# Hybrid decoder block on Trainium2: attention by 512 tokens and one key head, table casts in other places, and the second norm scaled by ScalarE

**Trace summary.** The page is one execution under the profiler, slowest core; times in us unless marked ns, Lnnn a source line. Parts: engine busy times, 40 slices in busy tenths (PEclk is TensorE's granted clock), DMA queues, the critical chain, the costliest instruction groups (busy, mean ns, idle before and its releaser), DMA issues.

```text
span 3688.1 us, 51492 instructions; the slowest of 8 cores (3658.8 to 3688.1 us)
## 1 busy us (share of the span) xinstructions
PE 2742.3 (74%) x14758; PEld 1361.4 (37%) x14992; DVE 2429.9 (66%) x6029; ACT 1147.3 (31%) x1792; POOL 480.1 (13%) x446
## 2 busy tenths in 40 slices
PE   2424955455485644437888899999989999999998
PEld 1311421222232433323433444444444444444444
DVE  6665335444511478986999899999989888533333
ACT  4411234444411333331333333333323333311111
POOL 3321020000021111120111102110121011000000
PEclk8756976788587867659999999999999999999999
DMA  4268899542415755547655677676677666776664
GB/s 107 63 94 117 109 118 113 78 57 46 80 46 128 180 146 157 140 137 240 189 169 182 198 234 243 205 216 216 206 232 225 215 209 194 242 229 192 188 193 141
DMA packets 357391, 597.26 MB, mean 162 GB/s; under 512 B 42928, under 2 KB 187568, under 8 KB 342576
## 3 DMA queue, kind: packets, MB, share of 16 engines
q1 hardware_dynamic: 313856, 424.53, 37.3%
q0 software_dynamic: 43264, 169.43, 24.2%
HBM read 570.32 MB, written 185.07 MB: 205 GB/s over the span
## 4 chain that ended last, share of the span: by engine, by line
PE 39%; DVE 16%; issue 5%; DMA 5%; ACT 2%; SPq 1%; POOL 1%; DVEq 0%; ACTq 0%; POOLq 0%
PE P L1403 18%; PE P L1393 18%; DMA s_sb<-sd 2%; PE P L1377 2%; DVE hbuf L1611 2%; DVE hbuf L1593 1%; DVE two L1574 1%; DVE trin L1561 1%; DVE E L1574 1%; DVE oh L1547 1%; DMA sd<-Uall 1%; DMA two<-sk_b 1%; DVE E L1577 1%; PE P L1344 1%; DVE two L1577 1%
## 5 line engine op out<-in xcount | busy, mean ns | idle before, releaser
L1403 PE MATMUL P<-hbuf 128*128 128x512 bf16 x3922 | 962.4, 385 | 109.0 <-DVE hbuf L1611 86.8
L1393 PE MATMUL P<-xgo,Uall 128*128 128x512 bf16 x4096 | 976.4, 382 | 17.6 <-DMA Uall<-ub 17.5
L1468 ACT ACTIVATE late<-P 128x512 bf16<-128x512 f32 x512 | 305.9, 597 | 1111.4 <-PE P L1393 1089.3
L1403 PEld LDWEIGHTS P<-hbuf 128*128 128x128 bf16 x4096 | 399.6, 99 | 610.7 <-issue 154.5
L1393 PEld LDWEIGHTS P<-xgo,Uall 128*128 128x128 bf16 x4096 | 394.3, 98 | 460.1 <-issue 30.5
L1593 DVE TENSOR_TENSOR hbuf<-late,wq 128x512 bf16<-128x512 bf16 x512 | 237.7, 464 | 293.3 <-ACT late L1468 281.1
L1456 ACT CAST stg<-P 128x512 bf16<-128x512 f32 x512 | 275.7, 592 | 482.5 <-PE P L1377 482.4
L1611 DVE TENSOR_TENSOR hbuf<-P,hbuf 128x512 f32<-128x512 f32 x476 | 327.0, 687 | 115.3 <-PE P L1403 113.6
L1281 POOL TENSOR_TENSOR oh<-oh,idxf 128x2048 bf16<-128x2048 bf16 x32 | 132.5, 4139 | 368.5 <-DVE oh L1544 328.7
L871 PE MATMUL P<-PTs,ones_bf 128*128 128x512 bf16 x116 | 52.1, 542 | 161.8 <-ACT PTs L904 161.8
L1290 POOL DMA_DIRECT2D mapd<-stg x64 | 36.1, 564 | 959.3 <-ACT stg L1456 957.9
(11 more groups left out here) (230 smaller groups left out, 3670.1 us busy)
## 6 DMA issues: line engine op xcount, KB each, us to landing
Uall<-ub SPq DMA_DIRECT2D x512, 256.0 KB, 3.5
hbuf<-vb SPq DMA_DIRECT2D x512, 256.0 KB, 4.3
mapd<-stg POOLq DMA_DIRECT2D x64, 1024.0 KB, 5.8
wq<-mapd SPq DMA_DIRECT2D x64, 1024.0 KB, 6.7
ub<-peer_u POOLq DMA_DIRECT2D x32, 1024.0 KB, 11.8
vb<-peer_v POOLq DMA_DIRECT2D x32, 1024.0 KB, 11.6
sd<-Uall SPq DMA_DIRECT2D x16, 1024.0 KB, 6.0
s_sb<-sd SPq DMA_DIRECT2D x16, 1024.0 KB, 8.7
```

What stands on the lines that cost most here:

```text
L1393: ins = e.matmul(P[S % 2][:], lhsT=Ub[S % NU][:, k * 128:(k + 1) * 128], rhs=xg[g % 2][:, :, k, :], start=k == 0, stop=k == 7)
L1403: ins = e.matmul(P[2 + p.n % 2][:], lhsT=Wb[:, t % 16, (p.o // 2) * 128:(p.o // 2 + 1) * 128], rhs=Vb[:, t % 16, (p.o % 2) * 512:(p.o % 2 ...
L1468: e.activation(out=Ab[S % 3], in_=P[S % 2][:], func=AF.Gelu).then_inc(gel, 1)
```

**Timings so far.**

- time, three runs: 3688.24, 3690.84, 3977.92 us; median 3690.84 us
- the profiled execution: own time, span of its slowest core: 3689.63 us, 3688.1 us
- spans of the eight cores: 3658.8 to 3688.1 us
- granted TensorE clock, mean of each core: 0.870 to 0.876
- busy: TensorE, VectorE, ScalarE, GpSimd: 74%, 66%, 31%, 13%
- attention: TensorE's waits for the block's exponential (line 904): 161.8 us
- from 500 to 1024 us: busy of the costliest group, TensorE's projections: 86.2 us
- 1300 to 1650 us (heads and routers before the main loop): VectorE, ScalarE busy: 300.9, 120.4 us
- main loop, 2200 to 3688 us: TensorE busy: 1421.1 us

**Task.**

```python
xn = rms_norm(h, ln1_g)
u_s5, q, k, v, gate_logits = split(xn @ w_in)            # 512, 1024, 256, 256, 2048
y_s5 = s5_mixer(u_s5, ...) @ w_s5_branch
# 16 query heads, 4 key heads, head size 64, window 128, blocks of 128 queries x 256 keys
q, k = rms_norm(q, q_norm_g), rms_norm(k, k_norm_g)      # over each head's 64
scores = where(valid, q @ k.T / 8 + bias, -1e30)
p = exp(scores - m); p = p / (sum(p) + exp(sink - m))
y_attn = (p @ v) @ w_attn_branch
h = h + (g_s5 * y_s5 + g_attn * y_attn) @ w_out
xn2 = rms_norm(h, ln2_g)
# PEER: 8 heads pick 16 of 128 x 128 experts for each token
s = (xn2 @ w_query) . sub_keys;  best 16 of each half, best 16 of the 256 sums, softmax
h = h + sum over chosen e of gate_e * gelu(xn2 . u_e) * v_e
```

**Modification.**

- Attention: the loop is now over four pieces of 512 tokens, in each over the four key heads, in each over four blocks (64 in all). One projection item of the next unit runs beside three of every four blocks; the values of all heads are projected once for each piece.
- Scores use two banks instead of four. The values carry a column of ones, and probabilities times values comes out with queries on partitions (65 columns for each head), so the denominator is one column: VectorE adds the sink, takes the reciprocal of 128x4 and scales; TensorE transposes the result and ScalarE copies it out.
- The query, key and value weights are loaded during the GLU stage, all at once, by GpSimd's queue.
- Table casts: before 12 in the GLU stage (8 to 19), 28 in the attention, 16 in the heads; now 12, 16, then 4 in the merge, 16 in the heads and 8 in the first 43 steps of the main loop, which waits for the last 16 at row 96.
- Second norm: VectorE's multiplication by row factor and weight becomes a ScalarE copy scaled by the row factor, and the weight is applied by columns in the copy after the transpose (one 128x1024 copy becomes eight of 128x128). The head's output projection uses banks 2 and 3 instead of 4 and 5, and the later heads start every 10 steps instead of 8.

```diff
+                    for a in range(4):          # GpSimd, in the GLU stage
+                        e.dma_start(out=w_q[:, :, a * 256:(a + 1) * 256], in_=w_in_v[...]).then_inc(wqkv_in[a], 16)
+                        for dup in range(2):
+                            e.dma_start(out=w_k[:, :, a, dup * 64:(dup + 1) * 64], in_=w_in_v[...]).then_inc(wqkv_in[a], 16)
+                        if a == 0:
+                            e.dma_start(out=w_v, in_=w_in_v[:, :, 1792:2048]).then_inc(wv_in, 16)
                     for i in range(8, 20):
                         e.wait_ge(glu_out, 4 * (i - 8) + 1)
                         cast_tables(e, i)
...
+            def block(B):                       # piece, key head, block of 128 queries
+                return B // 16, B // 4 % 4, B // 16 * 4 + B % 4
+            def item(B):                        # three of four blocks carry a projection item
+                u, i = (B + 4) // 4, (B + 4) % 4
+                return (3 * u + i, u, i) if i < 3 and u < 16 else None
...
+                    for B in range(-4, NBK + 1):          # TensorE
+                        it = item(B)
+                        if it:
+                            m, u, i = it
...
+                            for k in range(8):
+                                ins = e.matmul(P[bank][:], lhsT=lhs[:, k, :], rhs=xnT[:, k, c * 512:(c + 1) * 512], ...)
...
+                        if 0 <= B + 1 < NBK:
+                            scores(B + 1)                 # waits for the bias additions of block B
+                        if 0 <= B < NBK:
...
+                            for hh in range(4):
+                                for kb in keys(B):
+                                    ins = e.matmul(P[4 + B % 2][:, hh * 65:(hh + 1) * 65], lhsT=PTs[B % 2][:, kb, hh * 128:(hh + 1) * 128],
+                                                   rhs=v_all[:, n - 1 + kb, a, :], ...)
+                        if it:
+                            e.wait_ge(qk_sq, m + 1)
...
+                            e.matmul(P[6][:], lhsT=blk1_bf[:], rhs=sq[m % 2][:], start=True, stop=True).then_inc(ms_mm, 1)
+                        if 0 <= B - 1:
+                            e.wait_ge(ob_ok, B)
...
+                                ins = e.transpose(out=PT[:, t0:t0 + 128], in_=ob[(B - 1) % 2][:, j * 128:(j + 1) * 128], identity=id_bf[:])
...
+                    for B in range(-4, NBK + 1):          # ScalarE
+                        if it:
+                            e.activation(out=sq[m % 2][:], in_=P[2 + m % 2][:], func=AF.Square).then_inc(qk_sq, 1)
...
+                        if 0 <= B + 1 < NBK:
+                            e.wait_ge(sc_add, adds(n + 1))
...
+                            e.activation(out=PTs[n % 2][:, k0:2, :], in_=tmpS[n % 2][:, k0:2, :], func=AF.Exp).then_inc(p_done, 1)
+                        if it:
+                            sca.did(e.activation(out=rs[m % 2][:], in_=P[6][:], func=AF.Ln, scale=1.0 / 64, bias=epsc[:, 0:1]))
+                            sca.hold(e)
+                            e.activation(out=rs[m % 2][:], in_=rs[m % 2][:], func=AF.Exp, scale=-0.5).then_inc(rs_done, 1)
+                        if 0 <= B - 1:
+                            e.copy(out=aoT[:, 2 * a:2 * a + 2, n * 128:(n + 1) * 128], in_=PT[...]).then_inc(ao_out, 1)
...
+                    for B in range(-4, NBK):              # VectorE
+                        if 0 <= B + 1 < NBK:
+                            e.wait_ge(sc_mm, n + 1)
...
+                                e.tensor_tensor(out=tmpS[n % 2][:, kb, :], in0=P[kb][:], in1=BM[:, a, ...], op=ALU.add).then_inc(sc_add, 1)
+                        if 0 <= B:
+                            e.tensor_tensor(out=dn[:], in0=o4[:, :, 64], in1=esink[:, 4 * a:4 * a + 4], op=ALU.add).then_inc(den, 1)
+                            e.reciprocal(out=dn[:], in_=dn[:]).then_inc(den, 1)
+                            e.tensor_tensor(out=ob[B % 2][:]..., in0=o4[:, :, 0:64], in1=dn[:]..., op=ALU.mult).then_inc(ob_ok, 1)
+                        if it:
+                            e.wait_ge(rs_done, m + 1)
...
+                                    e.scalar_tensor_tensor(out=qbd[u % 2][hs, i, ...], in0=v4b(P[2 + m % 2][hs, :]),
+                                                           scalar=qgs[hs, 0:1], in1=v4b(rs[m % 2][hs, :]), ...).then_inc(qk_out, 1)
...
-HEAD = tuple(-142 + 3 * b for b in range(4)) + tuple(-128 + 8 * b for b in range(12))
+HEAD = tuple(-142 + 3 * b for b in range(4)) + tuple(-130 + 10 * b for b in range(12))
...
-                        e.wait_ge(cast_done, 16 * NCV)
+                        e.wait_ge(cast_done, 16 * 48)
...
+                        if L == 96:
+                            e.wait_ge(cast_late, 16 * 16)
...
-                    cast_tables(e, 48 + b)
+                    cast_tables(e, 40 + b)
...
+                    if 0 <= S < 48 and S % 6 == 0:
+                        e.wait_ge(gel, S + 1)
+                        cast_tables(e, 56 + S // 6)
...
+                    e.activation(out=xn2b[b % 2], in_=hbuf[:, b % 4, :], func=AF.Copy, scale=ss2[:, b:b + 1]).then_inc(xn2_done, 1)
...
-                    e.copy(out=xT[b % 2], in_=PT[:]).then_inc(xT_done, 1)
+                    for k in range(8):
+                        ins = e.activation(out=xT[b % 2][:, k * 128:(k + 1) * 128], in_=PT[:, k * 128:(k + 1) * 128], func=AF.Copy, scale=g2c[:, k:k + 1])
...
-                    e.scalar_tensor_tensor(out=xn2b[b % 2], in0=hbuf[:, b % 4, :], scalar=s_, in1=g2r[:], op0=ALU.mult, op1=ALU.mult).then_inc(xn2_done, 1)
```

More of the change, by code:

```diff
@@ L124, in build_nc @@
         wcast = sem("weights_cast")
+        cast_late = sem("cast_of_last_quarter_done")
         def cast_tables(eng, i):
@@ L638, in _ @@
                                             in1=tab[:, 512 * it:512 * (it + 1)].rearrange("p (h k) -> p h k", h=2), op=ALU.mult).then_inc(turned, 1)
+        mw = mix[:].rearrange("p k t -> p (k t)")
+        w_q = mw[:, 0:8192].rearrange("p (k n) -> p k n", k=8)
+        w_k = mw[:, 8192:12288].rearrange("p (k a n) -> p k a n", k=8, a=4)
+        w_v = mw[:, 12288:14336].rearrange("p (k n) -> p k n", k=8)
+        wqkv_in = [sem("w_qk%d_in" % a) for a in range(4)]
+        wv_in = sem("w_v_in")
         with contextlib.ExitStack() as sg:
@@ L724, in build_nc @@
         with contextlib.ExitStack() as sa:
[L725 to L731, removed]
+            BM = sbuf(sa, "BM", [128, 4, 1024])
+            maskt = sbuf(sa, "maskt", [128, 1024], BF16)
+            kT = sbuf(sa, "kT", [128, 4, T], BF16)
+            v_all = sbuf(sa, "v_all", [128, NB, 4, 65], BF16)
+            qbd = [sbuf(sa, "qbd%d" % i, [128, 2, 4, 256], BF16) for i in range(2)]
             sq = [sbuf(sa, "sq%d" % i, [128, 512], BF16) for i in range(2)]
@@ L735, in build_nc @@
             PTs = [sbuf(sa, "PTs%d" % i, [128, 2, 512], BF16) for i in range(2)]
[L736 to L739, removed]
+            ob = [sbuf(sa, "ob%d" % i, [128, 256], BF16) for i in range(2)]
+            dn = sbuf(sa, "dn", [128, 4])
+            esink = sbuf(sa, "esink", [128, 16])
             qgs = sbuf(sa, "qgs", [128, 1])
@@ L759, in build_nc @@
             av_mm = sem("av_matmuls_done")
-            den = sem("denominator_summed")
-            rec = sem("denominator_inverted")
+            den = sem("denominator_step")
+            ob_ok = sem("att_rows_normed")
+            at_tr = sem("att_rows_transposed")
             ao_out = sem("ao_written")
[L763 to L769, removed]
@@ L771, in build_nc, with keys, adds, outs @@
-            with nc.Block() as block:
-                @block.sync
+            NBK = 64
+            def block(B):
+                return B // 16, B // 4 % 4, B // 16 * 4 + B % 4
+            def keys(B):
+                return [0, 1] if block(B)[2] else [1]
+            def adds(B):
+                return sum(len(keys(i)) for i in range(B))
+            def item(B):
+                u, i = (B + 4) // 4, (B + 4) % 4
+                return (3 * u + i, u, i) if i < 3 and u < 16 else None
+            def outs(n):
+                return n // 3 * 5 + n % 3 * 2
@@ L782, in _ @@
-                @block.gpsimd
+                        e.dma_start(out=BM[:, a, :], in_=bias_t[:, a, :]).then_inc(bias_in, 16)
+                    e.wait_ge(ao_out, NBK)
+                @block_.gpsimd
                 def _(e):
-                    e.memset(ma[:, 0:8192], 0.0).then_inc(pool_set, 1)
+                    e.dma_start(out=maskt[:], in_=mask_t).then_inc(mask_in, 16)
+                    for i in range(2):
+                        e.memset(qbd[i][:], 0.0).then_inc(pool_set, 1)
                     e.memset(epsc[:], EPS).then_inc(pool_set, 1)
[L786 to L792, removed]
-                    for a in range(4):
[L795 to L811, removed]
@@ L813, in _ @@
-                @block.tensor
-                def _(e):
[L815 to L830, removed]
```

(106 more changed lines are left out.)

188 lines of the change are left out of this document (75 added, 113 removed).

**Forecast.** The attention was taken as bound by a ring between VectorE and ScalarE, no engine full. 3691 - 224 (attention) - 20 (heads) + 10 (casts in the main loop) = 3457 us; predicted 3460 us, range 3395 to 3535.

**After the run.** The kernel now needs 2.8% less time.

The kernel became faster, by 2.8%: 3585.7 us (median of 4 runs, 3578.2 to 3588.86) against 3689.54 us (median of 4 runs, 3686.29 to 3977.92), ratio 0.9718 with a 95% interval of 0.9698 to 0.9739. I had forecast 3460 us, range 3395 to 3535: the direction was right, the time lies outside the range, and the gain of 104 us is less than half of the 230 us that I expected.

The account below looks back on a forecast made before the run.

Parts of the forecast that it names:

- No engine full, a chain of short steps: Attention: no engine is full; the stage is a chain of short steps handed between engines, costing 567 us before the change.
- The ring of bias addition, exponential, logarithm, exponential and scaled write: Attention: a VectorE-ScalarE loop sets the pace, 5.5 us beside a query item, including some 0.3 us of handing over.
- 2.5 us for a block without an item beside it: Attention: a block with no projection item running beside it was to take 2.5 us.
- 18.3 us for a unit of four blocks: Attention: four blocks were to cost 5.5 + 5.5 + 4.8 + 2.5 = 18.3 us, sixteen such groups 293 us.
- the 4.8 that I gave a key item: Attention: a block with a key projection item beside it was to take 4.8 us.
- 343: Attention after the change: forecast to take 343 us instead of 567, 224 us less, all on the path.
- an allowance for the rest: Attention: value projections, the first unit and the entry were to add an estimated 50 us to the 293 us.
- The weights arrive a stage earlier: Start of the attention: weights come a stage earlier; before, TensorE waited 22.7 us for them.
- 567 us for the attention before: Attention before the change: counted as 567 us, including the 22.7 us wait for weights, and ending at 1024.4 us.
- 20 us less in the head stage: Head of the expert stage: VectorE, busiest there, loses 16 x 1.28 us; ScalarE, a third busy, takes the work: 20 us saved.
- 10 us back for eight casts in the main loop: Main loop: eight table casts move in, where rows of table U stream to TensorE, costing 10 us.
- The low clock throughout: Rival: low clock makes every ring 7 us or more, casts stall the main loop: 3640 us; within 2% 0.05, slower 0.01.

**Why the prediction had the direction and less than half the size.**

The main cause of the measured outcome is the attention: from first projection to first merge matmul it went from 548.5 to 379.9 us (medians of eight cores), 169 us less. Most of this is the shorter block. With the projection items no longer beside the blocks the stage grew by only 41.5 us, and 127 us of gain stood; a block then took 2.62 us, and 5.12 in the kernel before. The logarithm and the exponential over 128x512 are the largest part of that which a run shows by itself: put back into each block, with nothing else changed, their 79.5 us lengthened the stage by 74.7. What is left of the 127 us no run takes apart; VectorE's part of the denominator and product went from 1.84 to 0.75 us for a block, and the matmuls with ones are gone.

Against the gain stand, on the slowest core, 28 us between the last matmul of the GLU stage and the first projection (44 us of standstill came in place of the wait for weights), 25 us in the main loop and 13 us from the merge to the main loop: 172 - 66 = 106 us, about the 104 us of the two times.

- **No engine full, a chain of short steps: right.** VectorE, ScalarE and TensorE are busy 183, 172 and 213 of 358 us in the attention, and the durations of single operations are those of before.
- **The ring of bias addition, exponential, logarithm, exponential and scaled write: right where a query item runs.** I said 5.5 us for it; exponentials of neighbouring blocks start 5.45 and 5.53 us apart.
- **2.5 us for a block without an item beside it, and with it 18.3 us for a unit of four blocks: wrong.** The terms that I named for such a block make 2.7, and the last four blocks, behind which no unit follows, do start 2.62 us apart. But twelve units without value projections took 20.5 us on average. The scores at the head of a unit wait for its key item; TensorE idles 5.05 us, comes back at 1.2 GHz, and a projection of 3.62 us goes ahead of the second scores. The block at the change costs 3.4 to 4.9 us (2.7 right behind value projections), the one before it 6.1 in most units instead of the 4.8 that I gave a key item. The stage from the end of the GLU arithmetic to the last write of the attention took 407 us instead of 343. 44 of these 64 us belong to the next point; the other 20 are the change of units, net of an allowance for the rest that was too large. That another order of items or matmuls would remove them no run has tried.
- **"The weights arrive a stage earlier": the step that failed most.** I counted the wait of 22.7 us for the weights as gone and gave their new place no price. In the GLU stage GpSimd's queue already kept the DMA engines 91% busy (334 to 461 us), with casts landing 16 us after issue; behind the weights they landed after 49 us, and the block's end waited for them: 44 us in which the core stood still. With four of the twelve casts moved from the GLU stage to the attention the standstill went (45.4 to 8.3 us from last matmul to first) and the kernel took 3545 to 3553 us.
- **567 us for the attention before: mis-read by 12 us.** I let it end at 1024.4 us, which is an event of the merge's own wait for weights; the last write of the attention before ends at 1012.8. TensorE waits 21 us for the merge's weights in both kernels, which I had counted in part as attention.
- **20 us less in the head stage, since VectorE loses a pass and ScalarE has room for it: wrong.** From merge to main loop it took 520.9 us against 515.3. VectorE lost its 20.4 us, but ScalarE took on 53.5 us for a 16.2 us copy, in a chain that each head passes through, and the row factor is waited for as long as before (24.3 us against 24.1). With the norm put back on VectorE the stretch grew by 10.0 us, which is no more than the cores differ among themselves; so the move helped a little at most. That the longer chain on ScalarE ate the rest is argued, not shown. The wider spacing of the heads cost the stretch: at 9 steps instead of 10 it was 13.6 us shorter. But the kernel's time was the same, since the main loop then waited longer for its first rows.
- **10 us back for eight casts in the main loop: right in kind, a third of the size.** With these casts moved out, the loop took 2020.5 us instead of 2053.5, and the kernel 3546 to 3564 us. I had given no working for the 10 us. The mean DMA share in the loop of the kernel before was 0.66; TensorE's waits for rows of U were 17.5 us before, 43.7 with the casts and 21.1 without them (slowest cores).
- **The low clock throughout, as the way to no gain: it did not come true.** TensorE's granted clock over the attention was 0.80, against 0.75 before. It was low around the changes of units (0.50 from 633.5 to 639.5 us, behind one of them) and in the last four blocks, and not everywhere.

The errors add up: 44 us (queue), 20 (change of units), 12 (reading), about 32 (heads: -20 forecast, +12.5 on the slowest core) and 15 (loop) are 123 of the 126 us between 3460 and 3585.7.

The Trainium skill ("DMA: Bandwidth & Descriptors", section "Anatomy of one DMA — SWDGE (gpsimd) path") says that DMA engines don't wait on semaphores and simply consume their queues. This agrees with casts that GpSimd issued on time, every 10.4 us, and that landed 49 us later. The Trainium skill ("ScalarE: Activation LUTs", section "What ACT_TABLE_LOAD costs") gives an activation with immediate scale and bias as 186 ns and 0.833 ns for each column, and 93 ns more for each operand that is a column of scalars. By that one copy of 128 columns is an estimated 386 ns; the trace has 394 ns. By this estimate most of such a copy is the fixed part, which fits that eight of them take twice the time of one wide copy (2.19 us in the trace against 1.01).

**What to carry to other kernels.**

A load that is moved a stage earlier is not free because it is off that stage's chain: look at how long the transfers in its new queue take from issue to landing, and at what waits for that queue at the end. Price a software-pipelined loop at its seams too, where the next group's first step needs the last item of the present one, and not only in its steady state. Where a stage streams from HBM, a mean DMA share of two thirds does not mean room for more transfers: here eight casts of 1 MB cost a loop with a share of 0.66 some 33 us.

**What the runs showed of the hardware.**

- The drain of GpSimd at the end of the GLU block lasted until its DMAs had landed: 9.3 us before, 51.0 us after, and 50.7 us with four casts fewer (begun 42 us earlier), each time ending 1.2 to 1.6 us after the last cast landed; VectorE's took 0.7 us at the same place.
- Behind an idle time of 5.05 us TensorE ran at 1.2 GHz (granted clock 0.50): eight matmuls of 512 columns took 3.62 us there and 1.89 us elsewhere in the same unit.
- With nothing side by side, the stretch of four blocks was granted 0.50 and the stretch of items ahead of it 0.97. The low clock showed in the single steps (four score matmuls took 1.01 us instead of 0.60, seven projection matmuls behind the blocks 2.62 instead of 1.78), and blocks started 2.62 us apart, where some right behind value projections, with scores of 0.60 us, started 2.2 us apart.
